# Block-sparse attention: order of the projection units, key sums, choice of blocks, diagonal masks, and the last head's norm

### Which function is being tuned?

```python
q, k = rope(qkv[:, :, 0], pos), rope(qkv[:, :, 1], pos);  v = qkv[:, :, 2]
k_mean = jnp.mean(kb.astype(jnp.float32), axis=3)          # one mean per block of 256 keys
gate = jnp.einsum('bhsd,bhnd->bhsn', q.astype(jnp.float32), k_mean)
gate = jnp.where(past[None, None], gate, NEG_INF)
_, sel = lax.top_k(gate, n_sel)                            # three past blocks
...
s_own = jnp.where((kpos[None, :] <= qpos[:, None])[None, None], s_own, NEG_INF)
p = jax.nn.softmax(jnp.concatenate([s_sel, s_own], axis=-1), axis=-1)
...
h = h + moba_mixer(y, b_w_qkv[j], b_w_o[j])
h = h + conv_ffn(rms_norm(h, ffn_norm[i]), ...)
```

### What does the change do?

Units of heads 1 to 7 go in the order k, k, v, k, k, v, q, q, v, q, q, v. The key sums go from one VectorE reduction to eight ScalarE copies with a sum. The third largest of eight gate values, by VectorE's maximum instruction, replaces a count of larger ones. The diagonal mask is taken on the two 128x128 diagonal tiles alone. A head's first scores wait for its own query tile, not for all. The gate goes from step 13 to 14. In the last head ScalarE squares everything, VectorE makes the norm of tile 0 (GpSimd before) in steps 12 to 19 and that of tile 1 behind the steps, the sums of tile 2 go behind the output projection and those of tile 3 into the feed-forward layer.

```diff
 def act_squares(g, tt, c):
-    if g == 0:
-        return tt == 0 and c % 2 == 0
-    return g != 3 or c % 2 == 0
+    return g != 0 or tt == 0 and c % 2 == 0
...
+OTHER_UNITS = (0, 1, 8, 2, 3, 9, 4, 5, 10, 6, 7, 11)
 def units_of(h):
-    return FIRST_UNITS if h == 0 else tuple(range(12))
+    return FIRST_UNITS if h == 0 else OTHER_UNITS
...
-    if h < 7 and i == 13:
+    if h < 7 and i == 14:
         x.append(("gate", h + 1))
...
-    return [("out", 7, 3)] + last[:2] + [("stat", 2)] + last[2:] + [("stat", 3)]
+    return [("out", 7, 3)] + last + [("stat", 2), ("stat", 3)]
...
                         if G == 0 and n == 0 and b == 0:
-                            pe_sums(e, g, 3, (6, 7))
+                            pe_sums(e, g, 3, (6, 7) if l == 0 else CHUNKS)
...
-        if i == 0:
-            e.wait_ge(rope_ok.sem, rope_ok.at[h, 7])
+        if n == 0 and t < 2:
+            e.wait_ge(rope_ok.sem, rope_ok.at[h, UNITS.index(("q", t))])
...
+        if u == 5:
+            act_key_means(e, h)
+    def act_key_means(e, h):
+        e.wait_ge(rope_ok.sem, rope_ok.at[h, 3])
+        e.wait_ge(km_zero.sem, km_zero.at[h])
...
+        for n in range(8):
+            e.activation(out=junk_k[:, n % 2, :], in_=kT[h % 2][:, n * 256:(n + 1) * 256], func=AF.Copy, accum_out=km32[:, n:n + 1]).then_inc(km_sum.sem, 1)
+            if n >= 1:
+                e.wait_ge(km_sum.sem, km_sum.at[h, n - 1])
+        e.wait_ge(km_sum.sem, km_sum.at[h, 7])
+        e.activation(out=kmb[:, :], in_=km32[:, :], func=AF.Copy, scale=1.0 / 256).then_inc(km_ok.sem, 1)
...
-        if u == 5:
-            e.wait_ge(rope_ok.sem, rope_ok.at[h, 3])
-            e.reduce_sum(out=km32[:, :], in_=kT[h % 2][:, :].rearrange("p (n t) -> p n t", n=8), axis=AX.X).then_inc(km_sum.sem, 1)
-            e.wait_ge(km_sum.sem, km_sum.at[h])
-            e.tensor_scalar(out=kmb[:, :], in0=km32[:, :], scalar1=1.0 / 256, scalar2=None, op0=ALU.mult).then_inc(km_ok.sem, 1)
...
-        e.tensor_tensor(out=cmpt[:, :, :, :], in0=gm[:, :, :].unsqueeze(2).to_broadcast([128, 8, 8, 8]),
-                        in1=gm[:, :, :].unsqueeze(3).to_broadcast([128, 8, 8, 8]), op=ALU.is_gt).then_inc(gate.sem, 1)
-        e.reduce_sum(out=rank[:, :, :], in_=cmpt[:, :, :, :], axis=AX.X).then_inc(gate.sem, 1)
...
+        for a in range(8):
+            e.max(out=top[:, a, :], in_=gm[:, a, :]).then_inc(gate_top.sem, 1)
+        e.wait_ge(gate_top.sem, gate_top.at[h, 7])
+        e.tensor_tensor(out=rank[:, :, :], in0=gm[:, :, :], in1=top[:, :, 2:3].to_broadcast([128, 8, 8]), op=ALU.is_ge).then_inc(gate.sem, 1)
...
-            own = slice((n - 2 * t) * 256, (n - 2 * t) * 256 + 256)
+            own = bass.AP(tensor=p, offset=(n - 2 * t) * 256, ap=[[1024, 128], [512 + 128, 2], [1, 128]])
             e.wait_ge(p_exp.sem, p_exp.at[h, i])
-            e.tensor_tensor(out=p[:, :, own], in0=p[:, :, own], in1=cm[:, :, :], op=ALU.min).then_inc(p_own.sem, 1)
+            e.tensor_tensor(out=own, in0=own, in1=cm[:, :].unsqueeze(1).to_broadcast([128, 2, 128]), op=ALU.min).then_inc(p_own.sem, 1)
...
-                if h == 7 and i in (17, 18, 19):
-                    dve_y(e, 3, 1, {17: (0, 1, 2), 18: (3, 4, 5), 19: (6, 7)}[i])
+                if h == 7 and 12 <= i:
+                    dve_y(e, 3, 0, (i - 12,))
...
+                if extra == ("out", 7, 3):
+                    dve_y(e, 3, 1, (0, 1))
+                if extra[:3] == ("wo", 1, 3) and extra[3] < 6:
+                    dve_y(e, 3, 1, (extra[3] + 2,))
+            if h == 7:
+                dve_y(e, 3, 2, CHUNKS)
...
         load_through(("Wob1_0", 0))
-        pool_y(3, 0)
```

More of the change, by code:

```diff
@@ L78 @@
 HEADS = range(8)
-def pool_makes(g, tt, c):
-    return (g, tt) == (3, 0)
 def act_squares(g, tt, c):
-    if g == 0:
-        return tt == 0 and c % 2 == 0
-    return g != 3 or c % 2 == 0
+    return g != 0 or tt == 0 and c % 2 == 0
 SQ = [(0, tt, c) for tt in TILES for c in CHUNKS]
@@ L217, in bank_users @@
         for i in range(NS):
-            order += [("unit", h + 1, c // 2) for c in chunks_in(h, i) if c % 2 == 0]
+            order += [("unit", h + 1, units_of(h + 1)[c // 2]) for c in chunks_in(h, i) if c % 2 == 0]
             order += extras_in(h, i)
@@ L223, in bank_users @@
     for user in order:
-        b = user[2] % 2 if user[0] == "unit" and user[1] else 1 - b
+        b = OTHER_UNITS.index(user[2]) % 2 if user[0] == "unit" and user[1] else 1 - b
         bank[user], before[user], last[b] = b, last.get(b), user
@@ L365, in build_nc @@
     rs3 = alloc("rs3", [128, 2, 512], F32, at=set_at + 8192)
-    cmpt = alloc("cmpt", [128, 8, 8, 8], BF16)
+    top = alloc("top", [128, 8, 8], F32)
+    junk_k = alloc("junk_k", [128, 2, 256], BF16)
     mrep2d = alloc("mrep2d", [128, 256], BF16)
@@ L383, in build_nc @@
     mrow = alloc("mrow", [8, 1024], BF16, at=late + 6144)
-    cm = alloc("cm", [128, 2, 256], BF16, at=wsb_at)
+    cm = alloc("cm", [128, 128], BF16, at=wsb_at)
     mrep3d = alloc("mrep3d", [128, 256], BF16, at=wsb_at + 1024)
@@ L437, in build_nc @@
     rs_ok = sig("rs_ok", NT)
-    y_dve = sig("y_dve", [(g, tt, c) for g, tt in NT for c in CHUNKS if not pool_makes(g, tt, c)])
-    y_half, y_pool = (sig(n, [(g, tt, c) for g, tt in NT for c in CHUNKS if pool_makes(g, tt, c)]) for n in ("y_half", "y_pool"))
+    y_dve = sig("y_dve", [(g, tt, c) for g, tt in NT for c in CHUNKS])
     VB = [(half, vb, ch) for half in HALVES for vb in range(4) for ch in CHUNKS]
@@ L473, in build_nc @@
     vh_ok = sig("vh_ok", [(h, u) for h in HEADS for u in range(8, 12)])
-    km_sum, km_ok, gate_mm, flip_mm, mrow_ok = (sig(n, HEADS) for n in ("km_sum", "km_ok", "gate_mm", "flip_mm", "mrow_ok"))
-    gate = sig("gate", [(h, w) for h in HEADS for w in ("gm", "cmp", "rank", "sel", "nm")])
+    km_zero, km_ok, gate_mm, flip_mm, mrow_ok = (sig(n, HEADS) for n in ("km_zero", "km_ok", "gate_mm", "flip_mm", "mrow_ok"))
+    km_sum = sig("km_sum", [(h, n) for h in HEADS for n in range(8)])
+    gate = sig("gate", [(h, w) for h in HEADS for w in ("gm", "top", "nm")])
+    gate_top = sig("gate_top", [(h, a) for h in HEADS for a in range(8)])
     mask_out = sig("mask_out", HEADS, 16)
@@ L555, in pe_wait_y @@
     def pe_wait_y(e, g, tt, c):
[L556 to L559, removed]
+        e.wait_ge(y_dve.sem, y_dve.at[g, tt, c])
     def pe_gmlp_v(e, half):
@@ L726, in pe_chunk @@
     def pe_chunk(e, h, c):
-        u, half = c // 2, c % 2
+        u, half = units_of(h)[c // 2], c % 2
         kind, tt = UNITS[u]
@@ L733, in pe_chunk @@
             e.wait_ge(landed, value)
-        if c == 16:
+        if (u, half) == (8, 0):
             wt, landed, value = slab("Wvh%d" % h)
@@ L757, in pe_gate @@
         e.wait_ge(km_ok.sem, km_ok.at[h])
+        e.wait_ge(rope_ok.sem, rope_ok.at[h, 5])
         for a in range(8):
@@ L801, in pe_extra @@
         elif what == "stat":
-            pe_sums(e, 3, at[0], range(6) if at[0] == 3 else CHUNKS)
+            pe_sums(e, 3, at[0], CHUNKS)
         else:
@@ L843, in pe_attn @@
     def pe_attn(e):
[L844 to L847, removed]
+        for c in range(24):
+            pe_chunk(e, 0, c)
+            if c == 1:
                 pe_sums(e, 1, 3, (6, 7))
@@ L862, in pe_attn @@
             for extra in extras_behind(h):
-                pe_extra(e, *extra)
+                if extra != ("stat", 3):
+                    pe_extra(e, *extra)
     def square_slot_free(e, g, tt, c):
@@ L886, in act_rsqrt @@
             done = (g, tt - 2) if g == 3 else main[main.index((g, tt)) - 2]
[L887 to L891, removed]
+            e.wait_ge(y_dve.sem, y_dve.at[(*done, 7)])
         bank = bank_of("stat", tt)[:, :] if g == 3 else pb[STAT[g][tt % 2]]
@@ L980, in act_unit @@
                          func=AF.Copy).then_inc(vh_ok.sem, 1)
+        if u == 5:
[3 more added lines that the diff above has]
+        e.wait_ge(km_zero.sem, km_zero.at[h])
+        if h > 0:
+            e.wait_ge(gate_mm.sem, gate_mm.at[h - 1])
+        for n in range(8):
[4 more added lines that the diff above has]
+        e.activation(out=kmb[:, :], in_=km32[:, :], func=AF.Copy, scale=1.0 / 256).then_inc(km_ok.sem, 1)
     def act_exp(e, h, i):
@@ L1014, in act_attn @@
                     if c % 2 == 1:
-                        act_unit(e, h + 1, c // 2)
+                        act_unit(e, h + 1, units_of(h + 1)[c // 2])
                 if h == 7 and i > 0:
@@ L1027, in act_attn @@
                     act_turned(e, *extra[1:])
-                if extra == ("wo", 1, 3, 3):
-                    act_rsqrt(e, 3, 2)
                 act_squares_of(e, [extra])
+        act_rsqrt(e, 3, 2)
         act_rsqrt(e, 3, 3)
@@ L1089, in dve_y @@
         for c in cs:
-            if pool_makes(g, tt, c):
-                continue
             e.wait_ge(rs_ok.sem, rs_ok.at[g, tt])
@@ L1187, in dve_attn_consts @@
         e.wait_ge(iota_done.sem, iota_done.at["blk"])
```

(40 more changed lines are left out.)

### What did one profiled run look like?

One profiled execution on the slowest core, in us unless ns is written; L12 is line 12 of the kernel. 1 busy time (PEld: TensorE's weight loads), 2 busy tenths in 40 slices (PEclk: granted clock), 3 DMA queues, 4 the chain that ended last, 5 costly groups with the idle time before them and its releaser, 6 DMA issues.

```text
span 1837.6 us, 29909 instructions; the slowest of 8 cores (1832.1 to 1837.6 us)
## 1 busy us (share of the span) xinstructions
PE 1710.8 (93%) x9632; PEld 834.4 (45%) x9632; DVE 1302.8 (71%) x2024; ACT 958.1 (52%) x1543; POOL 203.4 (11%) x249
## 2 busy tenths in 40 slices
PE   5999999999999999998788889888689999999996
PEld 1454445444444444443455554555334444444442
DVE  4466428359993499927788877887769992599935
ACT  3742483149880388814254432545349870488713
POOL 0011101100000000000322211221500000000000
PEclk8999999999999999999899999999989999999998
DMA  8545535802212322250222321333022212222215
GB/s 210 104 64 87 115 58 75 133 14 44 35 27 37 57 36 35 32 112 1 50 51 50 50 49 26 50 56 57 1 35 35 39 29 43 47 35 43 33 24 183
DMA packets 45543, 103.97 MB, mean 57 GB/s; under 512 B 3728, under 2 KB 16016, under 8 KB 44752
## 3 DMA queue, kind: packets, MB, share of 16 engines
q0 software_dynamic: 23040, 68.17, 23.2%
q1 hardware_dynamic: 22352, 33.90, 7.3%
HBM read 159.59 MB, written 10.62 MB: 93 GB/s over the span
## 4 chain that ended last, share of the span: by engine, by line
PE 84%; DVE 9%; issue 4%; ACT 2%; DMA 0%; DVEq 0%; POOL 0%; ACTq 0%; POOLq 0%
PE pair L675 17%; PE pb L675 17%; PE pair L695 9%; PE pb L695 6%; PE pair L602 6%; PE pair L637 4%; PE pair L588 4%; PE pb L751 3%; PE pb L744 3%; PE pb L791 3%; PE pb L839 2%; PE pair L815 2%; PE pb L588 2%; PE pb L552 2%; PE pb L637 2%
## 5 line engine op out<-in xcount | busy, mean ns | idle before, releaser
L675 PE MATMUL pair<-yT,wslot 128*128 128x512 bf16 x1408 | 313.0, 380 | 0.0
L675 PE MATMUL pb<-yT,wslot 128*128 128x512 bf16 x1408 | 311.1, 379 | 0.0
L1163 DVE SCALAR_TENSOR_TENSOR tu<-au,cst,tu 128x512 f32<-128x512 f32 x352 | 264.9, 753 | 18.4 <-ACT tu L961 5.8
L1163 DVE SCALAR_TENSOR_TENSOR tg<-ag,cst,tg 128x512 f32<-128x512 f32 x352 | 264.4, 751 | 5.3 <-ACT tg L961 4.9
L989 ACT ACTIVATE pT<-pair 128x1024 bf16<-128x1024 f32 (+1 forms) x160 | 150.1, 939 | 185.9 <-PE pair L815 185.4
L1337 POOL DMA_DIRECT2D wslot<-wts x148 | 83.6, 566 | 1255.3 <-PE pb L675 626.4
L675 PEld LDWEIGHTS pair<-yT,wslot 128*128 128x128 bf16 x1408 | 138.2, 98 | 167.4 <-issue 2.2
L675 PEld LDWEIGHTS pb<-yT,wslot 128*128 128x128 bf16 x1408 | 137.8, 98 | 166.1
L873 ACT ACTIVATE sqb<-hT 128x512 bf16<-128x512 f32 x116 | 69.1, 625 | 223.2 <-DVE hT L1171 86.3
L751 PE MATMUL pb<-yT,wslot 128*128 128x512 bf16 x512 | 133.0, 394 | 5.2 <-DVE r L1208 3.1
L695 PE MATMUL pair<-actT,wslot 128*128 128x512 bf16 x616 | 135.3, 379 | 0.0
(11 more groups left out here) (131 smaller groups left out, 2394.2 us busy)
## 6 DMA issues: line engine op xcount, KB each, us to landing
wslot<-wts POOLq DMA_DIRECT2D x84, 512.0 KB, 5.7
wslot<-wts POOLq DMA_DIRECT2D x40, 256.0 KB, 3.9
wslot<-wts POOLq DMA_DIRECT2D x24, 352.0 KB, 4.3
hT<-xT SPq DMA_DIRECT2D x8, 1024.0 KB, 9.7
mrep<-maskrows SPq DMA_DIRECT2D x16, 384.0 KB, 10.4
outT<-hT SPq DMA_DIRECT2D x3, 2048.0 KB, 7.4
mrep<-maskrows SPq DMA_DIRECT2D x8, 512.0 KB, 6.5
wxd<-wts POOLq DMA_DIRECT2D x8, 352.0 KB, 8.7
```

What stands on the lines that cost most here:

```text
L675: mm = e.matmul(pb[bank], lhsT=wu[:, k, b, :], rhs=yT[:, k, ts(tt)], start=k == 0, stop=k == 7)
L1163: e.scalar_tensor_tensor(out=t[:, i, :], in0=a[:, lo:lo + 512], scalar=cw(l, chunk, k), in1=t[:, i, :], op0=ALU.mult, op1=ALU.add).then_in ...
```

### What were the times without the change?

| What | Value |
|---|---|
| time, median of 3 | 1838.88 us (1838.64 to 2062.79) |
| profiled execution | 1839.1 us, span 1837.6 us, slowest of 8 cores |
| busy | TensorE 1710.8 us (93%), VectorE 1302.8 (71%), ScalarE 958.1 (52%), GpSimd 203.4 (11%) |
| chain that ended last | TensorE 84%, VectorE 9%, issue 4%, ScalarE 2% |
| attention | about 872 to 1354 us of the span |
| ScalarE square of 128x512 (L873) | 625 ns each |
| ScalarE exponential of 128x1024 (L989) | 939 ns mean, two shapes |
| one step of the rotation on VectorE (L1206 to L1208) | 685 to 693 ns, 192 in all |

### What did the forecast say?

TensorE was taken to carry the program; savings of 4 us at the start, 26 in seven heads, 5 in the last head and 15 at the end sum to 50, giving 1788 us, 8 times in 10 between 1766 and 1810.

### Did it help?

The kernel now needs 0.56% less time.

The changed kernel takes 1831.65 us (median; 1839.63 for the kernel before in the same rounds), a ratio of 0.9944 with a 95% interval of 0.9921 to 0.9967. That is 8 us gained by the medians and 10 by the ratio, not 50.

The account below looks back on a forecast made before the run.

Parts of the forecast that it names:

- 4 us at the start: At the head of the attention stretch: 4 us saved.
- 26 in seven heads: In seven attention heads: 3.5 to 4 us saved per head, 26 us together.
- 5 in the last head: In the last head, where VectorE loses its squares: 5 us saved.
- 15 at the end: End of attention, 1319 to 1355 us: norms and sums moved later or off GpSimd save about 15 us.
- the relief of VectorE: Per head off VectorE: key sum 2.3 us, diagonal mask 1.4, choice of blocks perhaps 0.7; 4.4 of 38.75 us.
- strongest way to the other side: In every head, eight sums on ScalarE stop TensorE some 7 us, giving 1845 us; no separate chance given.
- The forecast's price for ScalarE: Per head, eight sums between two exponentials add perhaps 3.5 us; half a microsecond to one reaches TensorE.

### Why was the prediction wrong?

The main cause, outright: the change moved the kernel by 8 us and not by 50 because its work on the heads, which was to give 26 us, cost time instead. The forecast was the sum of 4 us at the start, 26 in seven heads, 5 in the last head and 15 at the end. On the slowest core of each run the start gave 3.6, the end 19.2 and the last head nothing, and heads 0 to 6 went from 364.0 to 378.9 us; on the fastest core of the changed kernel they took 368.2. TensorE lost its one long wait per head (3.5 us, for VectorE's masks behind the key sum) and got another of nearly the same length: in the new order of units, the turning (transposing) of the output of query tile 2 has to go into the PSUM bank of a query unit finished in that same step, which VectorE still has to read for the rotation. That wait takes 2.98 to 3.31 us in each of seven heads on the slowest core, 21.6 us in all. Giving that one instruction the other bank, and nothing else, brought the changed kernel from 1831.65 to 1819.51 us.

Point by point:

- **The step that failed** was to count the relief of VectorE as time: 4.4 us off its 38.75 us per head, so 3.5 to 4 us off the head, 26 us in seven heads. VectorE's part came nearly as said: it is busy 35.1 us in one such head, 3.65 less (a diagonal mask is 282 ns for 435; eight maxima, merged, take 0.64 to 0.82 us). But TensorE's long wait for VectorE was at one point of the head, and the forecast looked only at what left that point. It did not follow what the new order puts in front of the other points where the two meet, the two shared banks. Its strongest way to the other side, ScalarE held by the key sums, was another mechanism, which cost nothing that shows in the new order.

- **The forecast's price for ScalarE, half a microsecond to one per head, was wrong in both directions.** With one key sum of eight left on ScalarE, so that other blocks are chosen, the changed kernel took 1831.25 us and a middle head the same 47.4 us: in the new order the sums cost nothing that shows. With the old order of units and gate, and the eight sums, it took 1823.57 us, and there the sums, standing ahead of the copy of the turned output, made TensorE wait 2.84 us in a head. The 3.5 us that the sums take were nearly right: eight take 3.3 us, at 0.40 us from one to the next.

- **A gain in the heads exists, but neither order pays it out, and it is half of what was forecast.** With the old order and one sum of eight, so without either new wait, middle heads took 45.2 us and the kernel 1804.06 us. That is 1.7 to 2.4 us off a middle head of before (46.9 to 47.6 us), not 3.5 to 4, and 13.4 us off heads 0 to 6 (350.6 us), not 26: waits of 0.6 to 1.3 us for the masks, the gate and the normalization remain.

- **The end was right in kind and low in size.** Forecast: 15 us; measured: 19.2 us, from 40.61 to 21.36 us between the last score and the first up-projection on the slowest cores. The kernel before with the last head's part of the change alone took 1821.27 and 1825.23 us, less than with the whole change. The 4 us at the start were 3.6.

- **The last head's 5 us did not come** (50.17 to 50.29 us), though VectorE lost 5.3 us of work in it (34.89 to 29.59). TensorE's longest waits there are now two for ScalarE's norm factors, 4.4 us together (3.1 before), but what holds the head was not tried.

- **A cost that the forecast left out falls on the slowest core; its size stays open.** A weight buffer comes free when the last query unit is done; in the new order that is at step 17, not 12, so on core 4 its 512 KB load starts 1.2 us after the mask rows are sent, where it used to start 8 us before. Mask rows on core 4 then took up to 15.1 us to land (10.4 before), and VectorE waited 6.8 us for them in four waits; its worst head took 53.0 us. With those loads moved later, the median landing there fell from 9.8 to 5.5 us, but the kernel stayed at 1831.01 us: the last head kept its collision (58.0 us on the slowest core, where the rows held a mask 5.7 us), and the clock fell in other heads. So of the 10.7 us by which heads 0 to 3 differ between the slowest and the fastest core of the changed kernel, no run shows how much the rows make.

The Trainium skill, DMA: Bandwidth & Descriptors, section "Issuing engines are not separate DMA queues", says that transfers end on the same 16 DMA engines and interleave whichever engine starts them. The trace is in line with it: the load is started by GpSimd and the rows by SyncE, and with most of the loads moved away from them the rows landed sooner on seven of eight cores (medians of 9.8 and 5.5 us on core 4).

The Trainium skill, Perfetto Trace Analysis, section "Optimization Strategy", says that the same gap repeating on the engine that should be saturated can mean too little SBUF or PSUM. The trace agrees on the gap, about 3 us at the same step of each head, on a PSUM bank; but the amount of PSUM was not what lacked, since the other of the same two banks took the gap away. The same page of the Trainium skill, section "Optimizing Scalar/DVE Operations", says that moving work to ScalarE may make sense if VectorE is saturated. Here VectorE was not (busy 82% of a middle head), and the run with the old order shows the move costing 2.84 us per head in the wrong place.

### What carries over to other kernels?

A wait on an engine that is busy about 80% of a stretch need not be a lack of throughput: here it was one instruction that stood too late in that engine's order. Before counting freed time as gained time, write down for each shared bank who held it last, which engine empties it and what stands ahead of that in its queue, in the new order; then look at which loads start when buffers come free at another step.

### What was not expected?

- After the same wait of 3.1 us the granted clock stayed full in some heads and fell in others. In the run with the weight loads moved later, a 3.14 us wait on one core was followed by a stretch of 6.5 us at a mean granted clock of 0.55, that is, at 1.2 GHz for most of it; the head took 50.3 us with 43.1 us of TensorE work, while another core of the run passed the same step with the same wait at 1.00 and 47.4 us (40.3 us of work). So the same wait costs 3 or 6 us.
- A sum on ScalarE is two instructions, a copy of 404 ns and a reading of the accumulator of 190 ns, yet one sum follows the other every 0.40 us: the two overlap.
- Eight cores that agreed within 5.5 us spread over 11.3 us after the change, with the same program, and the slowest of eight is the time. The old order of units, with all else as changed, brought them back to 2.2 us; whether by the rows on time or by the other wait was not separated.
